# Hybrid decoder layer on eight cores: the recurrence's first key block moved ahead of the narrow attention block, and both recurrences started later

## The chip, the cores and the metric

The kernel runs on the 8 NeuronCores of one Trainium2 chip, without any exchange between the cores. The metric is the device time of the slowest core, in microseconds (us). Engines are named as in the profile: PE is TensorE, DVE is VectorE, ACT is ScalarE, POOL is GpSimd, SP is SyncE, which here issues the weight loads.

## The reference, cut to what matters

One decoder layer over 256 tokens of width 2048, float32:

```python
h   = rms_norm(x, norm1_g)
p   = h @ W_in     # cb, cc, cx (short conv), aq, ak, av (attention), gq, gk, gv, gz, gb, ga (gated DeltaNet)
y_A = cb * conv3(cc * cx), RMSNorm per group of 128
y_B = sliding-window attention (window 128, 8 query heads, 2 key/value heads of 64), RMSNorm per head
y_C = gated DeltaNet, 8 heads of 128: q, k, v = silu(conv4(gq, gk, gv)); q, k L2-normed;
      beta = sigmoid(gb); g = -exp(A_log) * softplus(ga + dt_bias), cumulative in a chunk;
      chunked form with the inverse of a unit lower triangular matrix; RMSNorm * silu(gz)
x   = x + concat(y_A, y_B, y_C) @ W_out
x   = x + relu(rms_norm(x, norm2_g) @ W_up)^2 @ W_down
```

## The kernel before

**Tiling.** Four groups of 64 own tokens times two halves of the output columns make the eight cores. A core sees up to 256 tokens of history (S), has 64 own ones (OWN), and streams all the weights that it needs, once: 328 chunks. A chunk is 256 rows (KPC = 2 tiles of 128) by 512 columns of weights, 512 KB. `blocks_of` (L70) orders the 13 column blocks of `W_in`, 8 chunks each: kv, gk, gv, gq, aq, gk, gz, gz, gv, gq, cc, cx, cb. So chunks 0 to 103 are `W_in`, 104 to 135 `W_out` (four quads of eight), 136 to 327 the MLP. The block kv (chunks 0 to 7) is narrow: keys, values and the two gate inputs, 272 columns.

**Three kinds of block.** kv, gk and gv are needed for all 256 tokens and at full precision: weights and activations are split into a high and a low part (`hi_of` on ACT, `lo_of` on DVE, three chunks ahead of PE), and PE runs 12 matmuls for a chunk (L1188 to L1190). The others are needed for the 64 own tokens, with a halo of 32 tokens for gq, cc and cx (L1201): two 64-column products for a chunk (L1195), which the trace shows as four matmul records. `beside(c)` says that a chunk is of this second kind; the helper `product` then splits its matmuls into two of 64 columns (L1213), otherwise it issues one (L1211).

**Order of the work.** Every engine runs one loop over the chunk number c, and after its part of chunk c it runs `side_work(c)`, in which each piece of the rest has a fixed c. An engine is in order: a piece that waits holds all behind it. For a block b, ACT copies the finished product from PSUM to `tok` at c = after(b) = 8(b+1), PE turns it (`turn_block`) one chunk later, ACT does the first tap of the causal convolution one chunk after that, DVE the other three taps in the three chunks from there and then frees the PSUM pair (`pair_free`). The products of blocks alternate between the two pairs of `main`; PE may not start block b before block b-2 has been freed.

**The recurrences.** Heads 0 to 3 and 4 to 7 are two recurrences i = 0, 1 of 30 steps s, `gdn(i, s)` on PE, ACT, DVE and POOL. Step s of PE is at c = GDN_START[i] + s * GDN_SPAN[i] // 30; the other engines do step s at the c of PE's step s-1. They start at 62 and 94 and span 30 and 32 chunks. Steps 0 to 8 are the front: norms of k and q, the decay factors (ACT Exp at DECAY_AT, two POOL passes over 128x1024 elements in `decay`, ACT Exp at DECAYED_AT, which waits for POOL), v turned (s = 4), the Gram product (s = 5), q by k (s = 6), transposes (s = 7, 8). Steps 9 to 20 are six levels of the inverse: an odd step multiplies on PE and ACT copies the result (L803), the even one multiplies again and DVE subtracts, masks and transposes (L1134, L1061, L1066, L1068). Steps 21 to 29 are the tail, after which `z_prod` lets PE begin a quad of `W_out`: chunk 120 for i = 0, chunk 128 for i = 1. For i = 1 the gate rows come back from DRAM by a DMA that ACT issues at c = ROWS_AT = 86; ACT waits for them at c = 90. A convolution into `gdn_v` for block 8 (gv) waits for step 4 of the first recurrence, which turns the old values.

**Loads.** SP loads two chunks at a time (1 MB, the first 16 and last 6 chunks one at a time), with five loads in flight, into slots: 18 at first, 32 once chunk 72 is done, 36 once the second recurrence has got past its front (C_SPARE). A load waits until PE has finished the chunk that held its slot.

**What the change touches.** L77 the block order; L105 the block numbers; L129 to L131 and L147 to L150 the places; `pair_ps` (L334), `turn_block_at` (L358), `raw`, `narrow`, `width` (L421 to L433), the SP loop (L459), `copy_block` (L605), the root of the input norm on ACT (L836), `three` (L1180), `w_in_chunk` (L1219), `turn_block` (L1285), and the packing of the weights on the host.

## Time and profile before

| what | us |
|---|---|
| median of the 3 runs shown (lowest, highest) | 577.26 (576.04, 577.61) |
| the profiled execution, its own time | 578.37 |
| its span on the slowest core (core 6) | 576.6 |
| spans of the eight cores | 570.6 to 576.6 |
| PE busy | 471.9 |
| DVE busy, ACT busy, POOL busy | 173.8, 144.7, 66.6 |
| chain that ended last: DMA, PE, DVE, ACT | 53%, 32%, 5%, 5% |
| moved by DMA | 175.71 MB, mean 305 GB/s |

The profile is of one execution, on its slowest core. Busy time counts matmuls whose ends are modelled. A row of a timeline has the start, the duration, the engine, the line, what it writes and reads, how many are merged (x), and in brackets the idle time before it with what ended it. The second part of the page cuts the span in 40 slices of 14.4 us, with a digit for each.

### The profile page before, as it was taken

Reading aid. Unit: us, or ns where it says so; the run is one execution under the profiler, and the core shown is the slowest. Engines: PE = TensorE matmul, PEld = TensorE weight load, DVE = VectorE, ACT = ScalarE, POOL = GpSimd, SP = SyncE. Lnnn points to the kernel's source line nnn. Section 1 sums busy time; section 2 is a strip of 40 time slices with the busy share of each in tenths; the row PEclk is TensorE's granted clock in tenths of the full one; section 3 lists DMA queues with packets and bytes.
Section 4 is the critical chain, followed back from the end, with each engine's and each line's share of the span. In section 5 each row is a group of like instructions: output and inputs, shape, how many; then the busy total and the mean of one; then the engine's idle time right before and its main releaser. Section 6 shows DMA issues by size and latency. Waiting matters only on the chain.

```text
span 576.6 us, 7508 instructions; the slowest of 8 cores (570.6 to 576.6 us)
## 1 busy us (share of the span) xinstructions
PE 471.9 (82%) x3100; PEld 237.1 (41%) x3100; DVE 173.8 (30%) x302; ACT 144.7 (25%) x252; POOL 66.6 (12%) x90
## 2 busy tenths in 40 slices
PE   2999998998999999788999999666666666666667
PEld 2987844853685453254544333111211121122213
DVE  2886734435656750576413000000000000000000
ACT  4964317436912151502113111000000000000001
POOL 1198501000303100232000000000000000000000
PEclk9999999999999999899999999999999989999999
DMA  7999779989846999999999999999999999999994
GB/s 213 314 332 324 236 257 245 342 282 323 290 146 195 322 334 254 343 360 328 317 284 314 338 332 339 334 333 331 339 334 334 334 337 338 331 335 338 338 325 144
DMA packets 28178, 175.71 MB, mean 305 GB/s; under 512 B 3024, under 2 KB 5616, under 8 KB 8560
## 3 DMA queue, kind: packets, MB, share of 16 engines
q1 hardware_dynamic: 27424, 173.44, 91.0%
q10 hardware_dynamic: 720, 1.79, 1.7%
q8 instruction: 24, 0.39, 0.3%
q14 instruction: 10, 0.08, 0.1%
HBM read 174.94 MB, written 0.28 MB: 304 GB/s over the span
## 4 chain that ended last, share of the span: by engine, by line
DMA 53%; PE 32%; DVE 5%; ACT 5%; issue 2%; POOL 1%; SPq 1%; ACTq 0%; DVEq 0%
DMA landing<-in_weights 24%; DMA late_landing<-in_weights 10%; DMA hi_landing<-in_weights 8%; PE main L1195 8%; DMA spare_landing<-in_weights 5%; PE side L1213 5%; PE main L1188 4%; PE main L1190 4%; PE main L1189 4%; DMA buf<-gate_rows 3%; DMA landing<-in_w_kv 2%; PE main L1201 1%; POOL x_sb L514 1%; ACT w_hi L587 1%; DVE gdn_k L1017 1%
## 5 line engine op out<-in xcount | busy, mean ns | idle before, releaser
L900 DVE TENSOR_TENSOR mix<-q_sq 128x256 f32<-128x256 f32 x16 | 6.8, 426 | 246.2 <-ACT q_sq L781 246.2
L1188 PE MATMUL main<-w_hi,h_hi 128*128 128x512 f32 (+1 forms) x160 | 62.2, 389 | 13.4 <-DVE ring L856 11.0
L1195 PE MATMUL main<-landing,mix 128*64 128x512 f32 x248 | 61.1, 599 | 13.9 <-DMA landing<-in_weights 12.2
L1195 PE MATMUL side<-landing,h_own 128*64 128x512 f32 x216 | 52.1, 615 | 19.7 <-DMA landing<-in_weights 19.7
L1190 PE MATMUL main<-w_hi,h_lo 128*128 128x512 f32 (+1 forms) x160 | 60.2, 376 | 0.0
L1189 PE MATMUL main<-ring,h_hi 128*128 128x512 f32 (+1 forms) x160 | 60.1, 376 | 0.0
L788 ACT ACTIVATE tok<-side,rstd 128x512 f32<-128x512 f32 x16 | 11.0, 687 | 192.3 <-PE side L1195 192.3
L858 DVE TENSOR_TENSOR ring<-landing,w_hi 128x1024 fp32r<-128x1024 f32 x32 | 43.4, 1367 | 27.0 <-ACT w_hi L587 26.9
L1195 PE MATMUL main<-landing,h_own 128*64 128x512 f32 x200 | 49.5, 599 | 0.0
L1195 PE MATMUL side<-late_landing,h_own 128*64 128x512 f32 x120 | 28.6, 602 | 13.8 <-DMA late_landing<-in_weights 13.8
L1188 PEld LDWEIGHTS main<-w_hi,h_hi 128*128 128x128 f32 x160 | 31.2, 195 | 21.0 <-issue 12.2
L1195 PEld LDWEIGHTS side<-landing,h_own 128*64 128x64 f32 x216 | 14.9, 139 | 54.5 <-issue 34.7
L1190 PEld LDWEIGHTS main<-w_hi,h_lo 128*128 128x128 f32 x160 | 31.1, 194 | 5.3
L1189 PEld LDWEIGHTS main<-ring,h_hi 128*128 128x128 f32 x160 | 31.2, 195 | 4.5
L587 ACT ACTIVATE w_hi<-landing 128x1024 fp32r<-128x1024 f32 x32 | 32.9, 1052 | 0.8 <-DMA landing<-in_weights 0.6
L1195 PEld LDWEIGHTS main<-landing,mix 128*64 128x64 f32 x248 | 16.2, 136 | 37.7 <-issue 28.2
L1195 PE MATMUL side<-spare_landing,h_own 128*64 128x512 f32 x96 | 22.9, 601 | 9.2 <-DMA spare_landing<-in_weights 9.2
L1195 PE MATMUL side<-hi_landing,h_own 128*64 128x512 f32 x80 | 19.1, 601 | 11.4 <-DMA hi_landing<-in_weights 11.4
L803 ACT ACTIVATE buf<-side 128x512 f32<-128x512 f32 x12 | 7.2, 598 | 70.1 <-PE side L1213 46.1
L542 POOL TENSOR_TENSOR buf<-buf,joins 128x512 f32<-128x512 f32 x12 | 16.5, 1374 | 61.4 <-DVE buf L1108 32.6
L1195 PEld LDWEIGHTS side<-late_landing,h_own 128*64 128x64 f32 x120 | 7.5, 136 | 34.6 <-DMA late_landing<-in_weights 24.3
L1195 PE MATMUL main<-late_landing,mix 128*64 128x512 f32 x72 | 16.8, 596 | 5.8 <-DMA late_landing<-in_weights 5.8
(261 smaller groups left out, 551.3 us busy)
## 6 DMA issues: line engine op xcount, KB each, us to landing
landing<-in_weights SPq DMA_DIRECT2D x92, 1024.0 KB, 15.5
late_landing<-in_weights SPq DMA_DIRECT2D x28, 1024.0 KB, 15.6
hi_landing<-in_weights SPq DMA_DIRECT2D x21, 1024.0 KB, 15.9
spare_landing<-in_weights SPq DMA_DIRECT2D x12, 1024.0 KB, 15.7
landing<-in_weights SPq DMA_DIRECT2D x14, 512.0 KB, 8.2
landing<-in_w_kv SPq DMA_DIRECT2D x8, 272.0 KB, 8.6
buf<-in_x_t SPq DMA_DIRECT2D x4, 512.0 KB, 9.1
buf<-gate_rows SPq DMA_DIRECT2D x2, 512.0 KB, 10.4
```

The costliest lines, as they stand in the source:

```text
L514: pool.tensor_tensor(buf[to], buf[to], buf[other], ALU.add).then_inc(x_sq_added, 1)
L542: pool.tensor_tensor(tiles(part(l), CT), tiles(comb, CT), over(joins[:, l], CT), ALU.mult).then_inc(gdn_Al, 1)
L587: act.activation(high(c), raw(c), ACT.Copy).then_inc(hi_ready, 1)
L788: act.activation(tok[:, f % 2], side[:, 2 + f % 2], ACT.Copy, scale=rstd2[:, 0:1]).then_inc(hid_copied, 1)
L803: act.activation(y_sb, side[:, 0], ACT.Copy).then_inc(gdn_Ysb, 1)
L858: dve.tensor_tensor(low(c), raw(c), high(c).bitcast(F32), ALU.subtract).then_inc(lo_ready, 1)
L900: dve.tensor_tensor(hid[:, f % 2], relu, relu, ALU.mult).then_inc(hid_ready, 1)
L1188: pe.matmul(o, hi, w_h, start=k == 0, stop=False)
L1189: pe.matmul(o, hi, w_l, start=False, stop=False)
L1190: return pe.matmul(o, lo, w_h, start=False, stop=k == KT - 1)
L1195: return pe.matmul(tiles(bank, CT)[rows], left, raw(c)[:, j * CT:(j + 1) * CT], start=first, stop=last)
L1213: ins = pe.matmul(o[rows], left[:, rows], right, start=start, stop=stop)
```

## The change

The block gk (keys of the first recurrence) comes first, as chunks 0 to 7, and the narrow block kv second, as chunks 8 to 15. The product of kv is accumulated, and its keys are turned, in two banks of `side` instead of in `main`, so that it holds no pair. Block 0 goes to the second pair of `main` (`PAIR`), the other blocks where they were. The root of the input norm is taken one chunk after block 0 (ROOT_LATE = 1), no longer three. The recurrences start at chunks 71 and 99 and span 28 chunks each. From these follow A_KV = 17 (before 12), C_SPARE = 109 (before 104), ROWS_AT = 95 (before 86), DECAY_AT = [72, 99] (before [63, 90]), DECAYED_AT = [74, 100] (before [65, 95]) and Z_AT = [99, 127] (before [92, 126]). Silu (SILU_AT = [34, 82]) and all convolutions but block 0's stay where they were.

```diff
-    return [("kv", at_k),
-            ("gk", gd_k), ("gv", gd_v), ("gq", gd_q),
+    return [("gk", gd_k),
+            ("kv", at_k),
+            ("gv", gd_v), ("gq", gd_q),
...
-    AT_KV, AT_AQ, AT_Z, AT_CC, AT_CX, AT_CB = 0, 4, 6, 10, 11, 12
-    CONV_BLOCKS = [1, 2, 3, 5, 8, 9]
+    AT_KV, AT_AQ, AT_Z, AT_CC, AT_CX, AT_CB = 1, 4, 6, 10, 11, 12
+    CONV_BLOCKS = [0, 2, 3, 5, 8, 9]
+    PAIR = [1 if b == 0 else b % 2 for b in range(NBLK)]
...
-    KV_LATE = 3
-    A_KV = CPB + 1 + KV_LATE
+    ROOT_LATE = 1
+    A_KV = CPB * (AT_KV + 1) + 1
...
-    GDN_SPAN = [30, 32]
+    GDN_SPAN = [28, 28]
     SILU_AT = [4 * CPB + 2, 10 * CPB + 2]
-    GDN_START = [8 * CPB - 2, SILU_AT[1] + 12]
+    GDN_START = [9 * CPB - 1, SILU_AT[1] + 17]
...
         def turn_block_at(b):
+            if b == 0:
+                return after(b) + ROOT_LATE + 2
             if b == AT_KV:
-                return after(b) + 3 + KV_LATE
+                return after(b) + 3
...
-                if c < CPB:
+                if of_kv(c):
...
                     if b == AT_KV:
+                        ps = side[:, m]
...
-                    act.activation(att_k[:], pair_ps(AT_KV)[:, 0:NB], ACT.Copy,
+                    act.activation(att_k[:], side[:, 0], ACT.Copy,
...
-                if c == CPB + KV_LATE:
+                if c == CPB + ROOT_LATE:
                     act.wait_ge(ssum_ready, 1)
...
-                if c == A_KV + 4:
-                    dve.wait_ge(att_qk, 1)
-                    dve.engine_nop().then_inc(pair_free, 1)
...
-                if c < CPB:
+                if of_kv(c):
                     w_h, w_l = (w[:, j] for w in narrow(c))
-                    o = main[:, b % 2, m, 0:width(c)]
+                    o = side[:, m, 0:width(c)]
...
-                if i == 0 and b >= 2:
-                    pe.wait_ge(pair_free, b - 1)
+                if i == 0 and b > AT_KV + 1:
+                    pe.wait_ge(pair_free, b - 2)
...
-                if c == CPB + KV_LATE - 1:
+                if c == CPB + ROOT_LATE - 1:
                     pe.wait_ge(x_sq_added, NCB - 1)
```

## Rows read from the trace of the kernel before

**Rows 1.** The page, part 2: DMA share in tenths, in 40 slices of 14.4 us.

```profile
DMA  7999779989846999999999999999999999999994
```

**Rows 2.** The chain that ended last, in order of time (start, length, what).

```profile
300.48 11.47 DMA late_landing<-in_weights
...
564.58 6.37 DMA landing<-in_weights
```

**Rows 3.** Timeline of SP around 290 us: weight loads issued.

```profile
282.69 11.54 SPq L465 DMA_DIRECT2D landing<-in_weights  x4
296.61 5.91 SPq L465 DMA_DIRECT2D late_landing<-in_weights  x4
```

**Rows 4.** Windows: length, busy PE, PEld, DVE, ACT, POOL, clock, DMA share, GB/s.

```profile
11.00:25.80 14.80, 14.60 (x97) 14.41 (x97) 11.72 (x22) 12.32 (x23) 0.21 (x1) 1.00 0.99 314
25.80:75.50 49.70, 48.91 (x230) 39.73 (x230) 35.64 (x52) 23.28 (x42) 35.49 (x57) 1.00 0.89 296
...
142.40:176.50 34.10, 33.13 (x178) 25.89 (x174) 21.51 (x25) 16.57 (x19) 8.60 (x4) 1.00 0.58 204
176.50:233.20 56.70, 54.52 (x542) 25.68 (x542) 25.26 (x51) 18.28 (x34) 6.17 (x5) 1.00 0.95 295
233.20:300.20 67.00, 58.03 (x555) 30.47 (x552) 35.44 (x57) 14.23 (x27) 11.62 (x8) 0.97 0.97 327
```

**Rows 5.** Timelines of ACT and DVE: first narrow and first full-width split.

```profile
9.47 0.66 ACT L585 ACTIVATE w_hi<-landing 128x544 fp32r<-128x544 f32 x1 [1.78 <-DMA landing<-in_w_kv]
...
23.43 1.06 ACT L587 ACTIVATE w_hi<-landing 128x1024 fp32r<-128x1024 f32 x1 [0.60 <-DMA landing<-in_weights]
24.52 1.23 DVE L858 TENSOR_TENSOR ring<-landing,w_hi 128x1024 fp32r<-128x1024 f32 x1 [1.56 <-ACT w_hi L587]
```

**Rows 6.** Timeline of PE in block 8, chunks 64 to 67.

```profile
150.43 1.10 PE L1211 MATMUL main<-fold,tok 128*128 128x64 f32 x8 [0.97 <-ACT tok L624]
...
156.92 1.03 PE L1438 MATMUL side<-ident,gdn_v 128*128 128x128 f32 x8
...
160.53 1.95 PE L1211 MATMUL side<-buf,gdn_k 128*128 128x128 f32 x16
```

**Rows 7.** Timeline of PE in block 9: starts of chunks 74 and 76.

```profile
182.24 1.03 PE L1195 MATMUL main<-landing,h_own 128*64 128x512 f32 x4
...
187.00 1.03 PE L1195 MATMUL main<-landing,h_own 128*64 128x512 f32 x4
```

**Rows 8.** Timelines of ACT, POOL and DVE: front of recurrence 0, copy and convolution.

```profile
145.23 1.11 ACT L591 ACTIVATE buf<-side,eps_col 128x1024 f32<-128x1024 f32 x1 [1.65 <-PE side L1213]
...
177.15 1.26 ACT L624 ACTIVATE tok<-main,rstd 128x512 f32<-128x512 f32 x2
...
182.95 1.56 ACT L710 ACTIVATE gdn_v<-main,cols_sb 128x256 f32<-128x256 f32 x4
...
148.10 2.82 POOL L553 TENSOR_TENSOR buf<-buf,upper_add 128x1024 f32<-128x1024 f32 x1 [52.50 <-ACT half L666]
151.00 2.76 POOL L556 TENSOR_TENSOR buf<-buf,gcum 128x1024 f32<-128x1024 f32 x1
...
187.01 3.33 DVE L1017 SCALAR_TENSOR_TENSOR gdn_v<-main,cols_sb,gdn_v 128x255 f32<-128x255 f32 x8
```

**Rows 9.** Timeline of DVE: one operation with POOL busy, and with POOL idle.

```profile
151.93 2.12 DVE L1081 TENSOR_TENSOR gdn_q<-gdn_q,half 128x256 f32<-128x256 f32 x1
...
238.91 0.43 DVE L1081 TENSOR_TENSOR gdn_q<-gdn_q,half 128x256 f32<-128x256 f32 x1 [0.62 <-ACT half L593]
```

**Rows 10.** Timeline of PE in the levels of recurrence 1, chunk 112.

```profile
275.95 1.09 PE L1213 MATMUL side<-buf 128*64 128x128 f32 x16 [0.65 <-DVE buf L1061]
```

**Rows 11.** Gate rows: the chain, the page's DMA issues, and PE at chunk 96.

```profile
213.22 18.13 DMA buf<-gate_rows
...
buf<-gate_rows SPq DMA_DIRECT2D x2, 512.0 KB, 10.4
...
240.09 0.28 PE L1213 MATMUL main<-halo_fold,tok 128*64 128x3 f32 x4 [3.81 <-ACT tok L624]
```

More of the change, by code:

```diff
@@ L332, in flat, with pair_ps, of_kv @@
             return t.rearrange("p a b -> p (a b)")
-        def pair_ps(i):
-            return main[:, i % 2].rearrange("p m n -> p (m n)")
+        def pair_ps(b):
+            return main[:, PAIR[b]].rearrange("p m n -> p (m n)")
+        def of_kv(c):
+            return c // CPB == AT_KV
         def side_ps(i):
@@ L432, in width @@
         def width(c):
-            return KVW + BA if c < CPB else NB
+            return KVW + BA if of_kv(c) else NB
         block = ctx.enter_context(nc.Block())
@@ L463, in _ @@
                     n, size = len(LOADS[u]), P * KPC * NB
-                    source = weights[(c - CPB) * size:(c - CPB + n) * size]
+                    first = c if c < CPB * AT_KV else c - CPB
+                    source = weights[first * size:(first + n) * size]
                     sp.dma_start(slots(c, n).rearrange("p u j n -> p (u j n)"), source.rearrange("(p x) -> p x", p=P)).then_inc(
@@ L582, in hi_of @@
                     act.wait_ge(chunk_done, hi_free(c))
-                if c < CPB:
+                if of_kv(c):
                     w_h, w_l = narrow(c)
@@ L628, in side_work @@
                 for b in range(NBLK):
-                    if c == after(b) + (KV_LATE if b == AT_KV else 0):
+                    if c == after(b) + (ROOT_LATE if b == 0 else 0):
                         copy_block(b)
-                if c == after(AT_KV) + KV_LATE:
+                if c == after(AT_KV):
                     act.wait_ge(blk_copied, AT_KV + 1)
@@ L741, in side_work @@
                     act.wait_ge(cm_sum, 1)
-                    act.activation(tok[:, 0, 0:OW], main[:, AT_CB % 2, 0, 0:OW], ACT.Ln, scale=1.0 / P,
+                    act.activation(tok[:, 0, 0:OW], main[:, PAIR[AT_CB], 0, 0:OW], ACT.Ln, scale=1.0 / P,
                                    bias=eps_col[:, 0:1]).then_inc(cm_ln, 1)
@@ L750, in side_work @@
                         act.wait_ge(blk_turned, b + 1)
-                        act.activation(mix_z(i), tiles(pair_ps(b % 2)[:, 0:OW], CT), ACT.Silu).then_inc(z_silu, 1)
+                        act.activation(mix_z(i), tiles(pair_ps(b)[:, 0:OW], CT), ACT.Silu).then_inc(z_silu, 1)
                     if c == after(b):
@@ L853, in lo_of @@
                 dve.wait_ge(hi_ready, SPLIT.index(c) + 1)
-                if c < CPB:
+                if of_kv(c):
                     w_h, w_l = narrow(c)
@@ L927, in side_work @@
                 if c == A_KV + 1:
-                    dve.wait_ge(blk_copied, 1)
+                    dve.wait_ge(blk_copied, AT_KV + 1)
                     b_in = ba[:, :, 0:HG].rearrange("p m h -> p h m")
@@ L1200, in halo @@
                 rows = slice(k % CT * HALO, (k % CT + 1) * HALO)
-                return pe.matmul(tiles(main[:, b % 2, 0], CT)[rows], h_own[:, k, 0:HALO], raw(c)[:, j * CT:(j + 1) * CT],
+                return pe.matmul(tiles(main[:, PAIR[b], 0], CT)[rows], h_own[:, k, 0:HALO], raw(c)[:, j * CT:(j + 1) * CT],
                                  start=k < CT, stop=k >= KT - CT)
@@ L1210, in product @@
                 if not beside(c):
-                    return pe.matmul(o, left, right, start=start, stop=stop)
+                    return pe.matmul(o, left[:, 0:P], right, start=start, stop=stop)
                 for rows in (slice(0, OWN), slice(OWN, P)):
@@ L1250, in w_out_chunk @@
                     if quad == 0 and n % 2 == 0:
-                        pe.wait_ge(pair_free, NBLK - 1 + n // 2)
+                        pe.wait_ge(pair_free, NBLK - 2 + n // 2)
                     if n == 0:
@@ L1290, in turn_block @@
                     pe.wait_ge(blk_copied, b + 1)
-                ps = pair_ps(b % 2)
+                ps = side_ps(0) if b == AT_KV else pair_ps(b)
                 if b == AT_KV:
@@ L1337, in side_work @@
                     pe.wait_ge(att_sq, 2)
-                    pe.matmul(main[:, AT_AQ % 2, 1, 0:OW], pair_ones[:], own_sq[:],
+                    pe.matmul(main[:, PAIR[AT_AQ], 1, 0:OW], pair_ones[:], own_sq[:],
                               start=True, stop=True).then_inc(att_sum, 1)
@@ L1380, in side_work @@
                     pe.wait_ge(cm_sq, 1)
-                    product(c, main[:, AT_CB % 2, 0, 0:OW], ones, own_sq[:]).then_inc(cm_sum, 1)
+                    product(c, main[:, PAIR[AT_CB], 0, 0:OW], ones, own_sq[:]).then_inc(cm_sum, 1)
                 for n in range(NCB):
@@ L1581 @@
         down = w_down[:, e * width:(e + 1) * width]
-        at = blocks[0][1]
+        at = next(col for kind, col in blocks if kind == "kv")
         gates = w_in.shape[1] - 2 * HG
         w_kv = chunks_of(np.concatenate([rows_in[:, at:at + 2 * KV * DA], rows_in[:, gates:]], axis=1))
-        parts = [chunks_of(rows_in[:, col:col + NB]) for _, col in blocks[1:]]
+        parts = [chunks_of(rows_in[:, col:col + NB]) for kind, col in blocks if kind != "kv"]
         for quad in QUADS:
@@ L1596 @@
         tiles = [t for part in parts for t in part]
-        first = w_kv.shape[0]
-        loads = [cs for cs in loads_of(first + len(tiles)) if cs[0] >= first]
-        weights = np.concatenate([np.concatenate([tiles[c - first] for c in cs], axis=1).reshape(-1) for cs in loads])
+        n_kv, at_kv = w_kv.shape[0], [kind for kind, _ in blocks].index("kv")
+        tiles[n_kv * at_kv:n_kv * at_kv] = [None] * n_kv
+        loads = [cs for cs in loads_of(len(tiles)) if tiles[cs[0]] is not None]
+        weights = np.concatenate([np.concatenate([tiles[c] for c in cs], axis=1).reshape(-1) for cs in loads])
         shared.append({"w_kv": np.ascontiguousarray(w_kv), "weights": weights,
```

26 lines of the change are left out of this document (13 added, 13 removed).

## The prediction

> **What bounds the kernel now.** I read the page's slices first. The reader is to see that the 16 DMA engines are at nine tenths or more in every slice but the last from the 23rd on, and in gaps before [rows 1]. So the end is a pure stream of weights, and something in the first 300 us decides when that stream starts to run without gaps. The chain of waits, read next, says when: from 300.48 us on it holds nothing but landings of weights, up to 564.58 us [rows 2]. The rest of the loads, from chunk 162 of 328, is 83 MB in 270 us, some 3.2 us for 1 MB. Third, SP's timeline: the last load of its row of four went out at 282.69 + 11.54 - 0.33 = 293.9 us, the next at 296.61 us, the last of that four at 302.2 us [rows 3]. Each of these waits for a slot, so for a chunk that PE has finished: the one at 293.9 us (chunks 156, 157) for chunk 121, the one at 296.6 us for chunk 123, the one at 300.5 us for chunk 127. After that PE runs through its backlog faster than DMA moves.
>
> The rule for the end is then: for every load, its issue plus 3.2 us for each MB still to move; the latest wins. Before, load 156 wins. Load 158 comes 2.7 us later with 3.2 us less to move, so it has 0.5 us of slack; load 162 comes 6.6 us later with 9.5 us less, so it has some 2.9 us. A microsecond that PE gains or loses before chunk 121 is one at the end; what DMA does before 290 us is not, as it follows PE there.
>
> Fourth, the windows, cut where PE starts chunks 62, 72, 95 and 128: 34.10, 56.70 and 67.00 us, with 1.0, 2.2 and 9.0 us of idle PE [rows 4]. The middle and the last can't give more than these 11 us.
>
> **The change part by part.** No matmul on a weight is added or taken away, so I sum stalls of PE.
>
> *The start.* The first weights to land are 512 KB, not 272 KB: 0.25 MB more at 314 GB/s [rows 4] is 0.8 us. They are split at full width: 1.06 us on ACT and 1.23 us on DVE, where the narrow ACT split takes 0.66 us [rows 5]; with as much again on DVE that is 0.9 us. PE starts 1.7 us later. Then it has 2.7 us or more for a full chunk, and a chunk needs 0.79 MB with x, 2.5 us at that rate: landings no longer lead. Before, the two blocks and block gv took 64.5 us with 1.0 us idle [rows 4], and first matmuls after a wait are longer by some 0.9 us more. Of this 1.9 us I let all go. New is the narrow block beside block 0's convolution: DVE has three passes, each of them half of the 3.33 us for eight [rows 8], between splits of 1.23 us, while PE takes 1.5 us for a narrow chunk (272 of 512 columns of the 2.8 us between [rows 6]'s products). I make the split of chunk 16 about 1 us late, less 0.3 for the slack around it: +0.7. Sum +0.5 us, bounds -1.5 (nothing late) and +2.5 (nothing of the 1.9 goes). The move of the keys to `side` removes a wait of PE at chunk 16 that is part of the 1.9. The rows out to DRAM are five chunks later on SP and the load behind them at most 1 us; DMA follows PE there, so it costs nothing.
>
> *Block 8 relieved (chunks 62 to 72).* The front of recurrence 0 leaves this full-width block: v turned 0.8 us, the Gram product 1.7 us [rows 6], and with the steps behind it 5.2 us of PE work, which goes elsewhere and is no gain. The gain is in stalls: ACT no longer has the two 1.1 us roots [rows 8] ahead of its copy, for which PE waited 0.97 us [rows 6]. With smaller gaps I take -1.7 us; bounds -0.7 and -2.2.
>
> *The front in blocks 8/9 (chunks 72 to 80).* Here PE takes 4.76 us for two chunks with two products [rows 7], not 2.8 us for one chunk as in block 8 [rows 6], and ACT and DVE have the convolution of block 8 at the same chunks. From PE's start of chunk 72 as 0: ACT ends the roots at 2.9 (it begins 0.2 before, 2.2 for k [rows 8], about 1 for q), copies block 8 until 4.1 (1.26 [rows 8]), so PE waits 1.3 us at chunk 73 to turn it. ACT's first Exp ends at 4.7. POOL's two passes, 5.6 us before [rows 8], end at about 9.8. ACT's second Exp stands at c = 74 *ahead* of the convolution's first tap, which can't start before 10.8 and ends at 12.4 (1.56 [rows 8]). Queued behind are DVE's taps (1.66 us each) and, in DVE's order, the front's own steps between them: 12.5 to 14.1 a tap, to 15.3 the decayed Gram product, to 16.9 a tap, to 17.3 q by k, to 18.9 a tap, to 19.5 `comb`. PE reaches step 7 at 13.9 and waits 1.4, reaches step 8 at 17.0 and waits 2.5, then 0.4 at step 9. Stalls: 5.6 us. In the levels that follow, steps 15 and 16 share chunk 85, since 28 chunks hold 30 steps; ACT's copy between them sits behind silu of q, which waits for the last tap: 2.0 us, and 0.8 us around it. Some 1 us more comes from the even steps that now fall in chunks with halos, so that the next chunk is a short one. Against it stands the 2.2 us idle before [rows 4], of which I take 1.7 to go. Sum 5.6 + 2.8 + 1.0 - 1.7 = +7.7 us; bounds +1 (if PE only loses as in the last front, below) and +11.
>
> For the POOL passes the row is: a DVE operation of 0.43 us took 2.12 us while POOL ran [rows 9]. The Trainium skill, "GPSIMD Engine Reference", section 1, states that POOL shares its SBUF interfaces with VectorE, with contention when a DVE instruction has two SBUF inputs; the rows agree. By that rule the product of k by beta could be held until POOL's first pass ends, at 7.7; PE asks for it at 8.9, so that this sum would stay.
>
> *Chunks 95 to 128.* The gate rows of recurrence 1 leave ACT's queue at c = 95, not 86, and ACT needs them at c = 99. Before, they took 18.13 us, PE stood 3.81 us behind ACT's copy at chunk 96 [rows 11]. That read went out in a full stream. At the new chunk 95 PE is slower than DMA, 4.7 us for two chunks against 3.2 us for the 1 MB that they free, so that one or two loads are ahead of it; the read on SP's queue took 10.4 us [rows 11]. I take 10: ACT has Exp and the k root done at 13.4, PE asks at 14.0 for the first half, and waits 0.3 us for the Gram product. The copy of block 11 at c = 96 now comes behind step 27 on ACT: 1.2 us of PE. The chain of the conv mixer at chunks 104 to 108 stays, among other steps. The levels in the `W_out` quads run at 4.5 us each with 0.65 us of stall [rows 10], six of them instead of four in that region, and one pair of steps shares chunk 113 (0.9 us). Step by step I get 67.0 us for chunks 95 to 128 without the half-clock stretch, which cost about 1.7 us before (clock 0.97 [rows 4]) and will come again: 68.7 against 67.0, with 3.6 us more work in the stretch (step 0 of recurrence 1 and step 26 of recurrence 0). So -1.9 us of stalls; bounds -5 and +6 (with 18.1 us for the rows).
>
> *At chunk 128:* +0.5 - 1.7 + 7.7 - 1.9 = +4.6 us. The tail of recurrence 1 now lies at chunks 119 to 126, so PE runs slower from 122 on: the end of chunk 123 is 5.1 us before that of 127, not 3.9. That takes 1.2 us off, and the 0.5 us of slack of load 158 another 0.5: **+2.9 us** at the end. The profiled execution took 578.37 us (span 576.6), 1.1 above the median of 577.26. 578.37 + 2.9 = 581.3; on the median's footing 580.2 us.
>
> **The rivals.**
> *A, slots and stalls shrink (faster):* DVE and ACT take the front as they did for recurrence 1, whose stretch holds most of its idle time at the gate rows. For it: 2.2 us idle in 56.7 with levels and the same convolution [rows 4]. Against: the Exp on ACT ahead of the taps. If 7.7 is 1.4, the end is 580.2 - 6.3 = 573.9 us.
> *B, it cancels:* 7.7 is 4.8, which is the front alone without silu's wait: 577.3 us.
> *C, the gate rows come late (slower by more):* they take 18.1 us as before [rows 11], ACT gets to the k root at chunk 95 + 18.6, and PE, at 14.0, waits 6 us: 586 us. It decides from 12 us of latency on. For it: 18.13 us. Against: 10.4 us.
> *D, the start alone counts:* the relief and the loss fall into time that DMA hides. Chain and slots speak against it, and it would be 577.8 us; it goes with B.
>
> **How the numbers follow.** Forecast 0.42, A 0.26, B with D 0.20, C 0.12. A change within 0.3% (1.7 us) can't be told from none here. Slower by more than that: C and 0.37 of the forecast, 0.49; within it 0.25 (B, D and 0.05 of the forecast); faster 0.26. The range 574.0 to 585.0 reaches A's and nearly C's time; the forecast's own is 577.5 to 583.
>
> **What would show it.** Right: PE idle of 5 us or more between chunks 72 and 80, with waits on ACT's copy and on DVE's `comb`; ACT waiting for POOL before its second Exp of recurrence 0; PE at chunk 72 about 6.5 us earlier and at chunk 128 about 4.6 us later than before; the gate rows landing in 8 to 12 us; DMA alone in the chain from about 300 us. Wrong: chunk 128 before 300 us, a stream of DMA that has gaps after 310 us, or a front whose stalls are under 3 us.

## The result, and the profile after

| | before | after |
|---|---|---|
| median of six runs each (lowest, highest), us | 577.43 (576.04, 578.46) | 581.42 (579.28, 584.53) |
| profiled execution, its span | 578.37, 576.6 | 580.83, 579.0 |
| spans of the eight cores | 570.6 to 576.6 | 575.1 to 579.0 |
| PE starts chunk 128, median core | 301.2 | 307.5 |

The ratio is 1.0099, with a 95% interval of 1.0067 to 1.0132. The change makes the kernel slower, by 4.0 us in the medians and by 5.7 us (3.9 to 7.6) in the ratio. The forecast was 580.2, +2.9 us. In four of the runs below some cores of the chip were at a lower granted clock throughout, so that these four are compared on the cores 0 to 3 alone.

The windows of the kernel after, on its slowest core (core 5), are cut where PE starts chunks 24, 62, 72, 80, 95, 104 and 128. Columns as in [rows 4]: length, then busy PE, PEld, DVE, ACT and POOL, then granted clock, DMA share and GB/s.

```profile
77.40:144.60 67.20, 63.60 (x371) 33.80 (x372) 30.03 (x69) 33.47 (x59) 1.89 (x1) 1.00 0.93 291
144.60:171.50 26.90, 26.90 (x122) 20.42 (x118) 7.95 (x10) 9.74 (x12) 0.00 (x0) 1.00 0.72 251
171.50:195.20 23.70, 20.25 (x157) 8.91 (x158) 16.77 (x27) 6.87 (x12) 7.33 (x4) 0.93 0.99 313
195.20:236.10 40.90, 38.52 (x424) 20.18 (x422) 20.28 (x38) 13.11 (x22) 5.13 (x4) 1.00 0.85 293
236.10:258.60 22.50, 18.24 (x170) 9.57 (x168) 9.48 (x17) 9.57 (x18) 5.25 (x2) 0.92 0.92 285
258.60:308.80 50.20, 43.83 (x440) 23.84 (x436) 24.95 (x40) 7.53 (x15) 8.32 (x6) 1.00 0.79 269
```

Chunks 62 to 72 take 26.9 us and have no idle PE left, where [rows 4] had 34.10 with 1.0 idle. The loss stands in the two windows at clock 0.93 and 0.92, with 3.4 and 4.3 us of idle PE in them. Before, only the stretch from chunk 95 on had a clock below 1.00, 0.97 over 67.00 us [rows 4].

The page's DMA slices, the chain of waits from where it holds DMA alone, and SP's loads from chunk 158 on:

```profile
DMA  8999669999959996797979999999999999999994
```

```profile
319.12 15.07 DMA landing<-in_weights
...
566.90 6.47 DMA landing<-in_weights
```

```profile
303.77 7.41 SPq L473 DMA_DIRECT2D late_landing<-in_weights  x4
```

The chain turns to pure DMA at 319.12 us instead of 300.48 [rows 2], five loads (5 MB) further on. That alone doesn't give the time at the end, as these are issues of two different loads, of which the later one took 15.07 us to land and the earlier one 11.47. The load of chunks 172 and 173 allows a comparison. It lands at 319.12 + 15.07 = 334.19 us, and before it landed at 311.96 + 15.63 = 327.59:

```profile
311.96 15.63 DMA spare_landing<-in_weights
```

So the stream is 6.6 us late there on the two profiled cores (4.3 in the medians of the cores), and only 2.4 at the end of the span. The stream of weights after that load ran faster in this execution than in the one of before: SP issued the loads of chunks 200 to 312 at 3.13 us for each MB instead of 3.15, in the median core. Slices 16, 17, 19 and 21, at nine tenths in [rows 1], are now at six or seven: PE hands slots back too slowly there.

The front of the first recurrence, chunks 72 to 80, in the timelines of ACT, POOL and PE (core 5):

```profile
174.16 1.25 ACT L633 ACTIVATE tok<-main,rstd 128x512 f32<-128x512 f32 x2
175.30 0.62 ACT L675 ACTIVATE half<-buf 128x512 f32<-128x512 f32 x1
180.52 1.06 ACT L678 ACTIVATE buf<-buf 128x1024 f32<-128x1024 f32 x1 [4.60 <-POOL buf L564]
181.49 1.55 ACT L719 ACTIVATE gdn_v<-main,cols_sb 128x256 f32<-128x256 f32 x4
...
178.59 1.90 POOL L564 TENSOR_TENSOR buf<-buf,gcum 128x1024 f32<-128x1024 f32 x1
...
175.46 1.09 PE L1305 MATMUL main<-ident,tok 128*128 128x128 f32 x8 [1.06 <-ACT tok L633]
...
186.93 1.08 PE L1200 MATMUL main<-landing,h_own 128*64 128x512 f32 x4
190.15 1.12 PE L1471 MATMUL side<-ident,buf 128*128 128x128 f32 x4 [2.14 <-DVE buf L1113]
191.20 1.98 PE L1200 MATMUL main<-landing,h_own 128*64 128x512 f32 x4
```

ACT stands 4.60 us at its second Exp until POOL is through, and the convolution's first tap is queued behind it. PE pays at step 8, 2.14 us for `comb`. Then four matmuls take 1.98 us instead of 1.08: the granted clock has dropped to the lower of its two levels, 1.2 GHz, after PE's pauses. All eight cores show this drop at 189 to 190 us. Before, none did, and all had one that began at 238 to 242 us, behind the wait at chunk 96 [rows 11] (on two cores twice as long, and two others had a second one at 268 us).

Chunks 98 to 103, in the timelines of POOL, DVE and PE (core 5):

```profile
249.76 2.76 POOL L564 TENSOR_TENSOR buf<-buf,gcum 128x1024 f32<-128x1024 f32 x1
...
246.56 0.87 DVE L1044 SCALAR_TENSOR_TENSOR fm_b<-fm_a,cols_sb,fm_b 128x64 f32<-128x64 f32 x4 [1.13 <-ACT fm_b L744]
...
250.69 2.50 DVE L1044 SCALAR_TENSOR_TENSOR fm_b<-fm_a,cols_sb,fm_b 128x64 f32<-128x64 f32 x4
...
253.99 1.23 DVE L1091 TENSOR_TENSOR buf<-buf,gdn_k 128x1024 f32<-128x1024 f32 x1
...
255.27 3.47 PE L1218 MATMUL side<-buf,gdn_k 128*64 128x128 f32 x32 [3.20 <-DVE buf L1091]
```

DVE's second tap of the conv mixer takes 2.50 us while POOL's second pass runs; the first took 0.87. The product of k and beta (L1091) stands behind it, PE waits 3.20 us, and the Gram product then runs at half clock. The granted clock falls on all eight cores at 253 to 255 us.

### The profile page after: what moved, and what is told of

It reads as the page before. It is cut to its first block, busy times and chain, and to the rows that moved or that the text cites. A ratio compares the mean times of both kernels' runs of the same rounds, so it can differ in the third digit from the quotient of the medians.

```text
span 579.0 us, 7556 instructions; the slowest of 8 cores (575.1 to 579.0 us)
## 1 busy us (share of the span) xinstructions
PE 474.3 (82%) x3126; PEld 239.5 (41%) x3126; DVE 172.2 (30%) x302; ACT 142.5 (25%) x250; POOL 65.3 (11%) x90
## 4 chain that ended last, share of the span: by engine, by line
DMA 48%; PE 34%; DVE 8%; ACT 6%; issue 2%; POOL 2%; SPq 0%; DVEq 0%; ACTq 0%; POOLq 0%
DMA landing<-in_weights 27%; PE main L1200 8%; DMA late_landing<-in_weights 8%; DMA hi_landing<-in_weights 8%; PE side L1218 7%; DMA spare_landing<-in_weights 5%; PE main L1193 4%; PE main L1195 4%; PE main L1194 4%; PE main L1206 2%; DVE gdn_k L1022 1%; DVE buf L1066 1%; DVE buf L1139 1%; POOL x_sb L522 1%; DVE gdn_v L1022 1%
## 5 line engine op out<-in xcount | busy, mean ns | idle before, releaser
L1200 PE MATMUL side<-landing,h_own 128*64 128x512 f32 x296 | 71.6, 611 | 29.0 <-DMA landing<-in_weights 29.0
L1193 PE MATMUL main<-w_hi,h_hi 128*128 128x512 f32 x128 | 51.9, 405 | 14.2 <-DVE ring L867 12.6
L1200 PEld LDWEIGHTS side<-landing,h_own 128*64 128x64 f32 x296 | 19.7, 138 | 76.7 <-issue 38.7
L1195 PE MATMUL main<-w_hi,h_lo 128*128 128x512 f32 x128 | 50.6, 396 | 0.0
L1194 PE MATMUL main<-ring,h_hi 128*128 128x512 f32 x128 | 50.6, 395 | 0.0
L1200 PE MATMUL main<-landing,mix 128*64 128x512 f32 x168 | 42.3, 600 | 7.6 <-DMA landing<-in_weights 6.1
L867 DVE TENSOR_TENSOR ring<-landing,w_hi 128x1024 fp32r<-128x1024 f32 x32 | 38.9, 1226 | 22.7 <-ACT w_hi L595 22.5
L1193 PEld LDWEIGHTS main<-w_hi,h_hi 128*128 128x128 f32 x128 | 24.6, 192 | 21.5 <-issue 13.1
L1195 PEld LDWEIGHTS main<-w_hi,h_lo 128*128 128x128 f32 x128 | 24.5, 191 | 5.4
L1200 PE MATMUL side<-hi_landing,h_own 128*64 128x512 f32 x80 | 19.1, 601 | 9.2 <-DMA hi_landing<-in_weights 9.2
L1194 PEld LDWEIGHTS main<-ring,h_hi 128*128 128x128 f32 x128 | 24.5, 192 | 4.9
L1200 PE MATMUL main<-spare_landing,mix 128*64 128x512 f32 x80 | 19.3, 600 | 7.6 <-DMA spare_landing<-in_weights 7.6
L550 POOL TENSOR_TENSOR buf<-buf,joins 128x512 f32<-128x512 f32 x12 | 16.4, 1370 | 47.4 <-PE side L1218 24.4
L1200 PEld LDWEIGHTS side<-late_landing,h_own 128*64 128x64 f32 x120 | 8.2, 139 | 30.0 <-DMA late_landing<-in_weights 18.1
L1218 PEld LDWEIGHTS main<-fold,tok 128*64 128x64 f32 x352 | 15.2, 138 | 11.4 <-issue 9.1
L812 ACT ACTIVATE buf<-side 128x512 f32<-128x512 f32 x12 | 7.2, 597 | 50.3 <-PE side L1218 43.4
## 6 DMA issues: line engine op xcount, KB each, us to landing
landing<-in_weights SPq DMA_DIRECT2D x93, 1024.0 KB, 14.7
buf<-gate_rows SPq DMA_DIRECT2D x2, 512.0 KB, 11.1
```

What stands on the lines that cost most here:

```text
L550: pool.tensor_tensor(tiles(part(l), CT), tiles(comb, CT), over(joins[:, l], CT), ALU.mult).then_inc(gdn_Al, 1)
L812: act.activation(y_sb, side[:, 0], ACT.Copy).then_inc(gdn_Ysb, 1)
L867: dve.tensor_tensor(low(c), raw(c), high(c).bitcast(F32), ALU.subtract).then_inc(lo_ready, 1)
L1193: pe.matmul(o, hi, w_h, start=k == 0, stop=False)
L1194: pe.matmul(o, hi, w_l, start=False, stop=False)
L1195: return pe.matmul(o, lo, w_h, start=False, stop=k == KT - 1)
```

## The experiments

Theory 1 is that the recurrences' new places cost the time, in the front at chunks 72 to 80 and at the collision at 98 to 103, each with a stretch of half clock behind it, and the swap next to nothing. Theory 2 puts the cost on the swap and its late start, theory 3 on both alike, and rival 3 on weight slots that come free late. The table holds what PE shows, as medians of the cores: the start of chunk 24, the length of each stretch between starts of chunks, the start of chunk 128, and PE's idle time between chunks 62 and 128 (length minus the union of its matmuls). The last column is the ratio of times to before on the same chip with its interval. The four rows at the foot are of the cores 0 to 3: medians of these, and in the last column microseconds of the slowest of them against before (571.2), with two standard errors.

| kernel | 24 | 62-72 | 72-80 | 80-95 | 95-104 | 104-128 | 128 | idle | against before |
|---|---|---|---|---|---|---|---|---|---|
| before | 75.3 | 34.1 | 20.8 | 35.9 | 23.4 | 43.9 | 301.2 | 12.4 | |
| before again | 75.1 | 34.1 | 20.8 | 35.9 | 23.3 | 43.9 | 300.5 | 12.3 | |
| after | 75.7 | 26.9 | 23.8 | 40.9 | 22.5 | 50.3 | 307.5 | 16.5 | 1.0099 (1.0067 to 1.0132) |
| swap alone | 75.8 | 34.3 | 20.8 | 35.9 | 24.1 | 43.9 | 302.3 | 11.9 | 1.0046 (1.0018 to 1.0074) |
| places alone | 74.9 | 26.9 | 23.8 | 40.9 | 22.3 | 51.3 | 306.3 | 16.6 | 1.0100 (1.0062 to 1.0137) |
| after, Exp behind tap | 75.7 | 26.9 | 20.8 | 40.9 | 22.4 | 50.3 | 304.3 | 15.1 | 1.0069 (1.0037 to 1.0100) |
| after, rows and decay early | 76.8 | 26.9 | 23.8 | 40.9 | 24.5 | 50.3 | 308.4 | 18.5 | 1.0142 (1.0105 to 1.0180) |
| after, both | 76.8 | 26.9 | 20.8 | 40.9 | 21.5 | 51.6 | 305.3 | 14.2 | 1.0049 (1.0030 to 1.0068) |
| swap, second recurrence moved | 77.6 | 34.3 | 20.8 | 33.7 | 16.8 | 50.3 | 300.6 | 11.0 | 0.9978 (0.9964 to 0.9992) |
| before, rows at 84 | 75.8 | 34.1 | 20.8 | 35.9 | 19.7 | 44.7 | 298.4 | 10.4 | 0.9936 (0.9916 to 0.9956) |
| second recurrence moved, old blocks | 74.7 | 34.1 | 20.8 | 33.7 | 16.8 | 50.3 | 297.9 | 11.0 | -2.5 ± 1.1 us |
| rows at 84, second at 97 | 74.7 | 34.1 | 20.8 | 33.7 | 19.5 | 47.4 | 297.1 | 11.1 | -2.4 ± 1.2 us |
| swap, rows at 84 | 76.4 | 34.3 | 20.8 | 35.9 | 20.5 | 43.9 | 299.0 | 10.4 | +1.3 ± 1.4 us |
| after, spare slots early | 76.0 | 26.9 | 23.8 | 40.9 | 22.6 | 50.3 | 307.6 | 16.5 | +8.5 ± 1.4 us |

### The two halves of the change

Swap alone, an edit of the kernel after:

```diff
-    GDN_SPAN = [28, 28]
+    GDN_SPAN = [30, 32]
-    GDN_START = [9 * CPB - 1, SILU_AT[1] + 17]
+    GDN_START = [8 * CPB - 2, SILU_AT[1] + 12]
```

> The kernel after with the two recurrences put back to chunks 62-92 and 94-126 (block swap alone). Theory 1 (the new places of the recurrences cost the time, the swap next to nothing): 576.5 to 578.5 us, the time of before; chunk 24 starts 0 to 1 us later than before in the median core, one stretch of half clock after 200 us as before, chunk 128 starts within 1.5 us of before. Theory 2 (the swap and its start cost it): 580 to 582 us, PE at chunk 24 and ever after 3 to 4 us late. Theory 3 (both add up): about 579.

Places alone, the opposite edit in the kernel before, with `left[:, 0:P]` in `product`:

> The kernel before with the recurrences at chunks 71-99 and 99-127 and the gram product's left side cut to 128 columns, the blocks in the old order (places alone). Theory 1: 580 to 582 us, as after: PE idle between chunks 72 and 80 of 5 us or more, a wait of 2 to 4 us on VectorE's k*beta product at chunk 103, and two stretches of half clock after 180 us where before has one. Theory 2 (swap): 576.5 to 578.5 us. Theory 3 (both add up): about 579.

The places alone have the whole loss (1.0100) and, from chunk 62 to 104, the windows of the kernel after. But the swap isn't free either: 1.0046, some 2.6 us, where theory 1 had at most 1.5, and PE has 3.4 us of idle at chunks 72 to 80 in the kernel after, not the 5 that theory 1 asked for. In the eight kernels with the swap PE starts chunk 24 at 75.7 to 77.6 us, 76.4 in the mean; in the six without, at 74.7 to 75.8, 75.1 in the mean. With both, the ratio is no higher than with the places alone. So the cost of the places is shown; that of the swap is 1.3 us at chunk 24, and at the end it depends on what else is there: 2.6 us here, nothing on top of the places, and two more values below.

### The front: ACT's second Exp behind the tap

```diff
-    DECAYED_AT = [DECAY_AT[0] + 2, GDN_START[1] + 1]
+    DECAYED_AT = [DECAY_AT[0] + 3, GDN_START[1] + 1]
```

> The kernel after with the second Exp of the decay (ScalarE, held 4.6 us at its queue's head for GpSimd's decay matrix) issued one chunk later, behind the first convolution tap of block 8. Theory 1, if the front at chunks 72-80 is what costs: 578 to 579.5 us, PE from chunk 72 to 80 in 20 to 21.5 us instead of 23.7, and perhaps no stretch of half clock at 190 us. Rival (the time in the front is covered by the 95-128 stretch or by the DMA stream, or the tap is late for another reason): 580.5 to 582 us, chunk 80 earlier but chunk 128 where it was.

Timelines of ACT and PE of this run, core 5:

```profile
179.03 1.57 ACT L719 ACTIVATE gdn_v<-main,cols_sb 128x256 f32<-128x256 f32 x4 [2.76 <-PE side L1443]
180.87 1.06 ACT L678 ACTIVATE buf<-buf 128x1024 f32<-128x1024 f32 x1 [0.27 <-POOL buf L564]
...
188.71 0.66 PE L1471 MATMUL side<-ident,buf 128*128 128x128 f32 x4 [0.67 <-DVE buf L1113]
189.30 1.08 PE L1200 MATMUL main<-landing,h_own 128*64 128x512 f32 x4
```

The tap goes out 7.2 us after PE's start of chunk 72, not 10.0, the Exp loses 0.27 us instead of 4.60, PE's wait falls from 2.14 to 0.67 us, and no core drops to 1.2 GHz in the front any more. The stretch takes 20.8 us instead of 23.8, and chunk 128 comes 3.2 us earlier. Of these 3.0 us some 1.2 are the clock: among the eight cores of "places alone" the three without a drop there took 22.6 us, the five with one 23.8. The ratio goes from 1.0099 to 1.0069, with intervals that overlap; the two were timed apart, each against its own runs of before, so the gain at the end isn't settled as finely as the one at chunk 80. Against a before of 577.4 us the theory's 578 to 579.5 us are ratios of 1.001 to 1.004. That gain did not come: 1.0069 is what the rival had. The rival's reason fails, as chunk 128 does move.

### The collision at chunks 98 to 103

```diff
-    ROWS_AT = GDN_START[0] + 24
-    DECAY_AT = [GDN_START[0] + 1, GDN_START[0] + 28]
+    ROWS_AT = GDN_START[0] + 20
+    DECAY_AT = [GDN_START[0] + 1, GDN_START[0] + 24]
```

> The kernel after with the gate rows' loads and GpSimd's decay matrix of the second recurrence four chunks earlier (rows at chunk 91, decay at 95), so that GpSimd runs beside other VectorE work than the conv mixer's second tap at chunks 98-100. Theory 1, with GpSimd's hold on VectorE as the cause of the 6.5 us gap at chunk 103: the tap that took 2.50 us takes under 1.2 us, PE's wait of 3.2 us for k*beta falls under 1.5 us, the gram product runs at full clock, chunks 95-128 take 68.5 to 70.5 us instead of 72.7, the time is 577.5 to 579.5 us. Rival (VectorE's queue is simply too full at chunks 99-103, GpSimd no matter): the wait stays at 2.5 us or more and the time within 1 us of 581.4. Second rival (GpSimd now holds something in chunks 95-97 as dear): the wait goes and as much appears there.

Timelines of ACT, POOL, DVE and PE of this run, core 0:

```profile
237.89 0.63 ACT L675 ACTIVATE half<-buf 128x512 f32<-128x512 f32 x1 [0.37 <-DMA buf<-gate_rows]
...
241.11 1.90 POOL L564 TENSOR_TENSOR buf<-buf,gcum 128x1024 f32<-128x1024 f32 x1
...
251.09 0.86 DVE L1044 SCALAR_TENSOR_TENSOR fm_b<-fm_a,cols_sb,fm_b 128x64 f32<-128x64 f32 x4
...
254.04 1.97 PE L1218 MATMUL side<-buf,gdn_k 128*64 128x128 f32 x32 [1.39 <-DVE buf L1091]
```

The same views, core 1:

```profile
245.23 0.63 ACT L675 ACTIVATE half<-buf 128x512 f32<-128x512 f32 x1 [6.24 <-DMA buf<-gate_rows]
...
258.74 0.87 DVE L1044 SCALAR_TENSOR_TENSOR fm_b<-fm_a,cols_sb,fm_b 128x64 f32<-128x64 f32 x4
...
247.61 0.38 PE L1218 MATMUL main<-halo_fold,tok 128*64 128x3 f32 x4 [5.47 <-ACT tok L633]
...
261.69 1.97 PE L1218 MATMUL side<-buf,gdn_k 128*64 128x128 f32 x32 [1.40 <-DVE buf L1091]
```

The theory's mechanism holds on all eight cores: with POOL's pass out of the way the tap takes 0.86 us instead of 2.50, the wait falls from 3.2 to 1.4 us, the Gram product runs at full clock, and the gap behind chunk 103 is 3.2 us instead of 5.6 to 6.9. Three cores (0, 5, 7) keep that gain: chunks 95 to 104 in 19.1 to 19.2 us, spans of 569.9 to 572.4. On the other five the gate rows took 13.9 to 14.7 us to land, not 8.6 to 8.8; ACT stood 5.5 to 6.3 us at them, PE up to 5.5 us behind ACT's copy, and these cores, with spans of 574.6 to 579.3, set the time (1.0142, where the theory had 577.5 to 579.5 us). As much as went at chunk 103 comes back at 95 to 97, as in the second rival of this run, but by the late rows of the prediction's rival C and not by POOL.

Both edits together, with the decay at chunk 96:

```diff
-    DECAYED_AT = [DECAY_AT[0] + 2, GDN_START[1] + 1]
+    DECAYED_AT = [DECAY_AT[0] + 3, GDN_START[1] + 1]
-    ROWS_AT = GDN_START[0] + 24
-    DECAY_AT = [GDN_START[0] + 1, GDN_START[0] + 28]
+    ROWS_AT = GDN_START[0] + 20
+    DECAY_AT = [GDN_START[0] + 1, GDN_START[0] + 25]
```

> The kernel after with the second Exp behind the convolution tap, the gate rows' loads at chunk 91 and GpSimd's decay matrix at 96: both stalls taken out together, the decay one chunk later than in the run where the rows came late on five cores. Theory 1: chunks 72-80 in 20.8 us, chunks 95-104 in 19 to 20 us where the rows land within 9 us and in 22 to 23 where they take 14; PE at chunk 128 at 301 to 303 us in the median core, a ratio to before of 0.998 to 1.004. Rival (the two stalls cover each other or come back in the steps behind): chunk 128 at 304 us or later, ratio 1.006 or more.

A miss for the theory's number. The rows took 10.7 to 17.2 us. On two cores (1, 6) chunks 95 to 104 took 19.1 us, as forecast, and chunk 128 came at 299.7 and 300.3 us. The second taps of the conv mixer are free of POOL now (0.87 us), but POOL's passes lie beside another operation ahead of them, DVE's L1160, which took 1.77 to 1.95 us on the six other cores, where it had taken 0.48 in the kernel after. PE waited 2.0 to 3.1 us for the Gram product there and, on all of these but core 3, ran it at half clock (2.9 to 3.4 us). On the four with the longest waits (0, 3, 4, 7) the rows had also come late, after 15.4 to 17.2 us, and ACT stood 2.8 to 4.6 us at them; this run doesn't part the two. Half of the loss goes (1.0049), but the kernel is still slower than before.

### Which of the two recurrences

```diff
-    GDN_SPAN = [28, 28]
+    GDN_SPAN = [30, 28]
-    GDN_START = [9 * CPB - 1, SILU_AT[1] + 17]
+    GDN_START = [8 * CPB - 2, SILU_AT[1] + 17]
```

> The kernel after with the first recurrence back at chunks 62-92 and only the second one at 99-127. Theory 1 (the front at 72-80 costs about 3 us, the collision and the shorter second recurrence the rest, after 62-72 gave 7 back): chunks 62 to 80 in 55 us as before, no stretch of half clock at 190 us, chunks 108 to 128 in 40 us as in the kernel after and not 33 as before, and a smaller stall at 97-103, since the decay matrix then has four chunks more; PE at chunk 128 about 304 to 309 us, the time 577 to 582 us on a chip where before takes 577. Rival (what costs is the first recurrence's place, the second follows from it): chunk 128 within 1.5 us of before, time as before.

Timelines of ACT and PE of this run, core 2:

```profile
234.77 0.63 ACT L675 ACTIVATE half<-buf 128x512 f32<-128x512 f32 x1 [7.84 <-DMA buf<-gate_rows]
...
236.91 1.26 ACT L633 ACTIVATE tok<-main,rstd_own 128x512 f32<-128x512 f32 x2 [0.70 <-PE main L1206]
...
238.23 0.28 PE L1218 MATMUL main<-halo_fold,tok 128*64 128x3 f32 x4 [0.40 <-ACT tok L633]
```

I had not expected this: the rival of this run is nearer. Chunks 108 to 128 do take 39.9 us, as the theory has it, and 104 to 128 6.4 us more than before, but 80 to 104 take 8.8 us less. ACT still waits 7.84 us for the rows, but the k root and the Exp stand behind the copy of block 11 now, not ahead of it, so PE waits 0.40 us for that copy instead of 3.81 [rows 11], and no core's clock drops there. The second recurrence's move gains, and the same move with the old blocks gains as much:

> The kernel before, its blocks in the old order, with only the second recurrence moved to chunks 99-127 (gram product's left side cut to 128 columns). The run with the swap and this move had a ratio of 0.998. Theory (the swap's start costs about 1 us of PE by chunk 24, the second recurrence's move gives 2 to 3 back): chunk 24 at 75.3 us in the median core instead of 77.6, chunk 95 to 104 in 16.8 us, PE at chunk 128 at 298 to 299 us, a ratio of 0.993 to 0.996. Rival (the start is covered by later slack, so that the swap costs nothing): 0.997 to 0.999 as with the swap.

Windows of that run, core 2, from the starts of chunks 80, 95 and 104 on:

```profile
196.10:229.80 33.70, 32.33 (x334) 14.59 (x331) 9.11 (x22) 12.00 (x22) 0.00 (x0) 1.00 0.97 305
229.80:246.50 16.70, 15.24 (x130) 6.70 (x128) 10.54 (x17) 8.29 (x15) 4.33 (x2) 1.00 1.00 343
246.50:296.80 50.30, 43.90 (x441) 23.93 (x437) 25.22 (x41) 7.53 (x15) 8.33 (x6) 1.00 1.00 333
```

Chunks 62 to 128 take 155.7 us there, 164.4 in the kernel after. So with the second recurrence moved first, its move gives 2.4 us of PE (158.1 before) and the first one's then costs 8.7. No run moves the first alone, and its move takes ROWS_AT and DECAY_AT[1] along, which are written as distances from GDN_START[0]: of the 8.7, 5.7 stand in chunks 95 to 104, where these two lie. 5.5 of the 8.7 are idle PE (16.5 against 11.0); the other 3.2 are time in which matmuls run, and the two drops of the clock account for them (6.8 us of each core at half clock in the kernel after, none on three of the four cores there).

### The gate rows in the kernel before

```diff
-    ROWS_AT = GDN_START[0] + 24
+    ROWS_AT = GDN_START[0] + 22
```

> The kernel before with ScalarE's loads of the gate rows two chunks earlier (84 instead of 86), ahead of its wait of 8 us. Theory: the rows take 18 us to land, so they land 3 us sooner, and PE's stall of 3.8 us at chunk 96 and the half clock behind it (5.6 us of gap) shrink to 1 to 3 us; chunk 104 starts 2 to 4 us earlier, time 0.3 to 0.6% under before. Rival 1: the landing is set by the queue of weight loads in front, it comes at the same moment, and nothing changes. Rival 2: ScalarE stands at the load until VectorE has freed its buffer (209.5 us) and the taps behind it come late: chunk 88 a microsecond later, the time as before or above.

Timelines of ACT and PE of this run, core 6:

```profile
210.06 1.02 ACTq L659 DMA_DIRECT2D buf<-gate_rows  x2
...
228.53 0.63 ACT L666 ACTIVATE half<-buf 128x512 f32<-128x512 f32 x1 [4.84 <-DMA buf<-gate_rows]
...
238.81 0.28 PE L1213 MATMUL main<-halo_fold,tok 128*64 128x3 f32 x4 [2.07 <-ACT tok L624]
```

One number changed, and the ratio is the lowest of this study: 0.9936 of before, so that this kernel is faster than both. The rows still take 18.1 to 19.3 us, but leave 3 us earlier, and chunks 80 to 95 stay at 35.9 us, so that the earlier load holds nothing up (rival 2). PE's wait falls from 3.81 to 2.07 us and on seven of the eight cores the clock doesn't drop at 240 us (on four it does at 265), so that chunks 95 to 104 take 19.7 us instead of 23.4.

With the second recurrence at chunks 97 to 126 on top (`GDN_SPAN = [30, 29]`, `SILU_AT[1] + 15`), and with the block swap under it:

> The kernel before with the rows' loads at chunk 84 and the second recurrence at chunks 97-126 (29 chunks). If the two gains add (each had its own stall of 3 to 4 us to take): chunk 128 at 297 us or earlier, ratio 0.990 to 0.993. If both take the same stall (PE waiting behind the rows at chunk 96), the ratio is that of the better one, 0.993 to 0.995. If the denser second recurrence costs more than it gives: 0.996 or more.

> The block swap alone with the rows' loads at chunk 84, against the ratio of 0.9936 that the old blocks had with them: a second measure of what the swap by itself costs, on another base. If the start costs 1 us of PE and passes to the end: 0.995 to 0.998. If the swap's 0.5 per cent in the first such comparison was chance: 0.992 to 0.994.

The first gives -2.4 ± 1.2 us, no more than either gain by itself. PE's wait behind the rows shows why: 2.07 us with the rows earlier, 0.40 with the second recurrence moved, and 0.40 with both, so that little is left of it for the second edit to take. The second gives +1.3 ± 1.4 us, where the same edit on the old blocks gave -3.7 ± 0.9 on the same measure: the swap costs 5 ± 1.7 us on this base, though PE starts chunk 128 only 0.6 us later with it. The +1.3 is above both outcomes that the expectation named. Under the second recurrence's move it costs 1.3 ± 1.5 (-1.2 against -2.5, the same measure). Both differences are of runs on different chips, each against before on the same chip. What the swap costs beyond its 1.3 us at chunk 24 stays open.

### Slots, and the chip

```diff
-    C_SPARE = GDN_START[1] + 10
+    C_SPARE = GDN_START[1] + 5
```

> The kernel after with the spare weight slots handed to SyncE five chunks earlier (at chunk 104, where the kernel before has it, instead of 109). Theory 1 (the recurrences' stalls cost the time, the slots little): PE at chunk 128 as in the kernel after, 307 us, and a ratio of 1.008 to 1.010. Rival 3 (weights start late because slots come free late): the loads between 270 and 300 us issue 2 to 5 us earlier, the ratio falls to 1.004 or less though PE's table up to chunk 128 is unchanged.

PE's table is that of the kernel after to 0.3 us, and the time isn't lower. Counted from PE's start of chunk 104, SP issues the loads of chunks 138 to 143 4.4 to 7.9 us sooner, but those from chunk 144 on within 0.1 us of where they were, in the medians of the cores 0 to 5: they wait for PE either way. This rival falls.

> The kernel before, unchanged, for a profile from the chip and hour of the other runs. If the transfers' rate belongs to the kernel's form, the tail (chunks 200 to 312) takes 3.15 us per MB again as in the first profile; if it belongs to the chip, it takes 3.09 to 3.11 as in the kernels with one part of the change. PE starts chunk 128 at 301 us in the median core in either case, and 238 to 242 us has a stretch of half clock on every core.

By SP's issues, in the median core, the tail took 3.155 us for a MB again (3.154 in the first profile), and 3.14 to 3.16 in the three edited kernels beside it. The four kernels of the first batch took 3.09 to 3.11 on another chip, and the four at the foot of the table 3.09 to 3.12 on a third. Kernels of different form agree on one chip and differ between chips, so that the rate goes mainly with the chip. The kernel after, with 3.13 in the first profile, stands 0.02 under before; whether that is its form isn't shown. The granted clock's drop at 239 to 242 us is there on all eight cores again.

## Why the prediction was right, and where not

**The bound.** Right in kind: weights wait for slots that PE gives back, and DMA alone stands in the chain behind it, though from 319 us on and not from about 300. By the rule of issue plus 3.2 us for each MB load 156 binds before (293.9 us) and load 158 in the kernel after (303.77 us, one MB less to move): 303.77 - 3.2 - 293.9 = +6.7 us on the profiled cores, +4.4 in the medians of the cores. The landing of load 172 bears it out, +6.6 and +4.3. The span is only 2.4 us longer, because the rest of the stream ran faster in that execution, which no term of the sum had. The timed runs, with +4.0 in the medians and +5.7 in the ratio, are near the rule's +4.4. One reading was too narrow: the slices are at nine tenths from the 14th on [rows 1], not from the 23rd, so that the chain, and not the slices, shows where PE stops to count.

**The start, +0.5.** In its bounds: PE's first weight matmul is 1.5 us later in the median core (forecast 1.7), chunk 24 is 0.4 us later there and 1.3 us in the mean of the kernels with the swap. On the profiled cores chunk 24 stands at 77.4 against 75.5. What it costs at the end is the least settled term.

**Chunks 62 to 72, -1.7.** Forecast 27.2 us (34.1 less 5.2 of work and 1.7), measured 26.9, so -2.0.

**The front at 72 to 80.** The mechanism is the one named: ACT 4.60 us at the second Exp, PE waiting for ACT's copy (forecast 1.3, measured 1.06) and for `comb` (2.5, 2.14). The size was too large. I had 5.6 us of stalls, and 5 or more as a sign of being right; PE has 3.4 us of idle there against 0.8 before. The wait at step 7 was 0.25 us, not 1.4, and the one at step 9 didn't come. Some 1.2 us come from the clock instead, which was not in this term. Moving the one Exp took 3.0 us back. The k by beta product of this front took 1.22 us from 175.07 on and was under way when POOL's first pass began at 176.06, so that POOL didn't hold it. The rule of the Trainium skill, "GPSIMD Engine Reference", section 1, by which it could have, left the sum alone, as I had it.

**Chunks 80 to 95.** For 72 to 95 the sum gave 66.0 us and the trace shows 64.6 (23.70 + 40.90). The step that I priced at 2.8 us is there. Timelines of ACT and PE of the kernel after at chunk 85:

```profile
211.66 0.60 ACT L812 ACTIVATE buf<-side 128x512 f32<-128x512 f32 x1 [4.23 <-PE side L1218]
212.62 0.42 ACT L727 ACTIVATE gdn_q<-gdn_q 128x256 f32<-128x256 f32 x1 [0.36 <-DVE gdn_q L1022]
...
212.40 1.09 PE L1218 MATMUL side<-buf,half 128*64 128x128 f32 x16 [0.79 <-ACT buf L812]
```

But ACT's copy ran ahead of silu of q, not behind it, so the 2.0 us for that order didn't come; only the two steps in one chunk did. The term of +7.7 for chunks 72 to 95 was too large by the 1.4 us: it came to 6.3.

**Chunks 95 to 128, -1.9.** This is the step that failed. Forecast 68.7 us, measured 72.7 on the profiled core: +2.1 us of stalls, not -1.9. The gate rows came as forecast (8.8 to 10.1 us for the later of the two), but I gave PE's wait for the Gram product 0.3 us where it had 3.20. Of that, 1.8 us are the tap held by POOL, which the run with the decay moved took away, and 1.1 us were mis-timed without it (1.4 us stayed). That is 2.9 of the 4.0 us missed; I haven't traced the other 1.1 to a step. The Gram product at half clock, 3.47 us instead of 1.97, is not part of it: the sum had 1.7 us for one such stretch. I had the row for the larger part: a DVE operation of 0.43 us took 2.12 beside POOL [rows 9], and I weighed that only for the front. The Trainium skill, "SBUF — State Buffer", section "SBUF: two separate sides", calls the port pair that DVE and GpSimd share an exclusive lock, taken by a DVE operation with two SBUF inputs when the GpSimd one reads SBUF: whoever starts first keeps it for its whole instruction. The trace agrees: the tap begins at 250.69 us, POOL's pass ends at 252.52, the tap at 253.19. By that rule it would take 252.52 - 250.69 + 0.87 = 2.7 us; it took 2.50.

**One stretch of half clock.** I carried one (1.7 us) over from before. After has two on every core. The one at 253 to 255 us is the one that I carried, at another place; the one at 189 to 190 us, some 1.2 us, was in no term and no rival.

**At chunk 128, +4.6.** Measured +6.3 in the median core and +8.6 on the profiled ones. Of what lies behind chunk 62 the sum had -1.7 + 7.7 - 1.9 = +4.1 us, and the traces have -2.0 + 6.3 + 2.1 = +6.4: two terms too high by 0.3 and 1.4, one too low by 4.0. From there to the end I took off 1.7, and by the rule the medians of the cores lose 6.3 - 4.4 = 1.9. "After, both" against "before again", on one chip, has +4.8 at chunk 128 and a ratio worth +2.8 us; "places alone" has +5.1 and 5.8. So in the times between nothing and 2 us goes on the way, and the runs don't settle it finer. That 580.2 is within 1.2 us of the measured median is in part luck: terms missed in both directions.

**The rivals.** A (the front as cheap as recurrence 1's) asked for 72 to 95 without new stalls: it had 5.8 us of idle there against 2.2. B cancels, but the ratio's interval excludes 1. C's mechanism set no time in the kernel after, and did in the run with the rows at chunk 91, with landing times of 14 us. Its threshold of 12 us was too high for rows at chunk 95: on core 7 of the kernel after they took 10.06 us, ACT stood 0.33 us at them and PE's wait for the Gram product was 3.52 us instead of 3.20; on core 0 of the places alone it was 10.43, 0.69 and 3.90. D put everything on the start: the places alone refute it. What I didn't see is that the two moves differ in sign. I summed the second recurrence's move into one stretch with a reappearing wait, while alone it gains 2.4 us of PE.

## What to carry to other kernels

Price a moved step by each engine that it now runs beside: a POOL pass over SBUF can hold a short DVE operation with two SBUF inputs until the pass ends (0.43 us became 2.12, 0.48 became 1.95, 0.87 became 2.50). On an in-order engine, put the instruction that waits for a slow partner behind those that don't; one such reordering was worth 3 us of PE here, and sending one small load two chunks earlier made the kernel with the lowest ratio. Count a pause of PE with the clock that may follow it, and time the parts of a change apart before adding them: here the sum hid a gain of 2.4 us of PE and a loss of 8.7 on top of it.
